# Expert stage of a streaming encoder step: another order of the SyncE loads and of one VectorE addition

## What was changed

SyncE's hand-written prologue, loop and epilogue become one loop body, `loads(i, k)`, for the steps e = 0 to 125. Each turn waits for `low_u(e)` and loads u of block e + 2, waits for `weigh(e)` and loads w of block e + 2, and waits for `low_v(e)` and loads the next v. Before, a prologue loaded u of blocks 2 and 3 and w of block 2, and the loop took in turn: u of block e + 3 (after `low_u(e+1)`), the next v (after `low_v(e-1)`), w of block e + 2 (after `weigh(e)`). In VectorE's odd steps `add_turn(q, 1)` goes from in front of `add_row(0)` to behind `low_a`. The number and the size of the loads and all of the arithmetic stay.

```diff
--- before.py
+++ after.py
@@ -2116,28 +2116,18 @@
                 load_v(0, 0)
                 load_v(0, 1)
 
-                sp.wait_ge(ul_ready, 1)
-                load_u(2, 0)
-                sp.wait_ge(ul_ready, 2)
-                load_u(3, 1)
-                sp.wait_ge(p_ready, 1 + 1)
-                load_w(2, 0)
-
-                with sp.Fori(0, NKEY // 2 - 2) as i:
-                    for k in (1, 2):
-                        e = i * 2 + k
-                        sp.wait_ge(ul_ready, e + 2)
-                        load_u(e + 3, k - 1)
-                        sp.wait_ge(vl_ready, e)
-                        load_v(i + 1, k - 1)
-                        sp.wait_ge(p_ready, e + 1 + 1)
-                        load_w(e + 2, k % 2)
-                for e in (NKEY - 3, NKEY - 2):
-                    sp.wait_ge(vl_ready, e)
-                    load_v((e + 1) // 2, (e + 1) % 2)
-                    if e + 2 < NKEY:
-                        sp.wait_ge(p_ready, e + 1 + 1)
-                        load_w(e + 2, e % 2)
+                def loads(i, k):
+                    e, s = i * 2 + k, k
+                    sp.wait_ge(ul_ready, e + 1)
+                    load_u(e + 2, s)
+                    sp.wait_ge(p_ready, e + 1 + 1)
+                    load_w(e + 2, s)
+                    sp.wait_ge(vl_ready, e + 1)
+                    load_v(i + 1, s)
+
+                with sp.Fori(0, NKEY // 2 - 1) as i:
+                    loads(i, 0)
+                    loads(i, 1)
 
             @block.gpsimd
             def _(pool):
@@ -2275,10 +2265,10 @@
                         low_v(e - 1, 1 - s)
                     dve.wait_ge(w_in[s], 16 * (i * 2 + k // 2 + 1))
                     weigh()
+                    add_row(0)
+                    low_a()
                     if k % 2 and not first:
                         add_turn(q, 1)
-                    add_row(0)
-                    low_a()
                     add_row(1)
                     add_early()
```

## What the kernel has to compute

```python
h = jnp.einsum('nd,nhkd->nhk', xb, u[idx]).astype(jnp.float32)
a = (jax.nn.gelu(h) * g).astype(xb.dtype)
return jnp.einsum('nhk,nhkd->nd', a, v[idx])
```

## The kernel as it stood

| | |
|---|---|
| median of 3 runs (lowest to highest) | 4571.93 us (4570.19 to 4583.81) |
| the profiled execution's own time | 4570.19 us |
| span of the profile | 4568.3 us |
| PE busy over the span | 76% |
| VectorE busy | 69% |
| DMA engines' mean rate over the span | 229 GB/s |
| granted TensorE clock, mean | 0.812 |

### One profiled run, no edit

How to read it: one execution, slowest core, us unless ns; L and a number is a source line. 1 busy time by engine, 2 the same in 40 slices (tenths; PEclk the granted TensorE clock), 3 DMA queues, 4 the chain that set the end, 5 groups by cost and what they waited for, 6 DMA issues and landing times. The chain is left out here.

```text
span 4568.3 us, 47457 instructions
## 1 busy us (share of the span) xinstructions
PE 3461.7 (76%) x15093; PEld 2695.8 (59%) x15093; DVE 3171.1 (69%) x5667; ACT 1132.0 (25%) x2139; POOL 1418.5 (31%) x1124
## 2 busy tenths in 40 slices
PE   5878874288768869768355636636999999999996
PEld 4655354267635557533244636625888888888885
DVE  3231118665567866556577499976999999999997
ACT  2222121111111211111011115533333333333333
POOL 0000000035444555435465104422333333333331
PEclk8956987699856655578687668867999999999998
DMA  3412210278788777678877302249999999999995
GB/s 120 134 44 101 92 56 1 90 229 296 266 260 283 240 248 254 210 267 268 304 249 242 103 10 79 78 125 336 360 360 357 353 357 362 358 361 361 362 357 216
DMA packets 405065, 1044.45 MB, mean 229 GB/s; under 512 B 42416, under 2 KB 157232, under 8 KB 371632
## 3 DMA queue, kind: packets, MB, share of 16 engines
q0 software_dynamic: 147520, 672.07, 41.6%
q1 hardware_dynamic: 237968, 361.25, 22.6%
q10 hardware_dynamic: 19440, 9.44, 0.7%
HBM read 971.22 MB, written 72.48 MB: 228 GB/s over the span
## 5 line engine op out<-in xcount | busy, mean ns | idle before, releaser
L111 POOL DMA_INDIRECT row<-in_peer_u_rows,gidx x384 | 484.9, 1263 | 721.6 <-DVE row L136 473.7
L136 DVE SCALAR_TENSOR_TENSOR row<-row,gx 128x1024 f32<-128x1024 f32 x384 | 463.5, 1223 | 156.2 <-DMA row<-in_peer_u_rows,gidx 143.8
L2325 PE MATMUL exp_h<-exp_xh,exp_uh 128*128 128x512 f32 x1024 | 401.6, 392 | 59.8 <-DVE exp_xl L2293 55.5
L139 DVE SCALAR_TENSOR_TENSOR H<-row,coef,H 128x1024 f32<-128x1024 f32 x256 | 326.2, 1284 | 151.8 <-DMA row<-in_peer_v_rows,gidx 139.3
L111 POOL DMA_INDIRECT row<-in_peer_v_rows,gidx x256 | 310.1, 1211 | 308.6 <-DVE H L139 253.8
L2326 PE MATMUL exp_h<-exp_xl,exp_uh 128*128 128x512 f32 x1024 | 400.9, 392 | 0.0
L2327 PE MATMUL exp_h<-exp_xh,exp_ul 128*128 128x512 f32 x1024 | 400.5, 391 | 0.0
L122 POOL DMA_INDIRECT late_row<-in_peer_v_rows,gidx x128 | 121.7, 951 | 845.4 <-DVE H L2261 844.2
L2149 POOL DMA_INDIRECT exp_uv<-in_peer_uv,gidx x256 | 341.5, 1334 | 133.0 <-issue 76.5
L2249 DVE SCALAR_TENSOR_TENSOR exp_uv<-exp_uv,exp_gx 128x1024 f32<-128x1024 f32 x256 | 312.9, 1223 | 44.5 <-DMA exp_uv<-in_peer_uv,gidx 43.0
L2255 DVE SCALAR_TENSOR_TENSOR H<-exp_uv,exp_coef,H 128x1024 f32<-128x1024 f32 x256 | 327.6, 1279 | 0.0
(11 more groups left out here) (475 smaller groups left out, 7706.2 us busy)
## 6 DMA issues: line engine op xcount, KB each, us to landing
exp_u<-in_peer_u SPq DMA_DIRECT2D x128, 512.0 KB, 8.6
exp_v<-in_peer_v SPq DMA_DIRECT2D x128, 512.0 KB, 8.9
s_w<-btop_tile_w SPq DMA_DIRECT2D x4, 8192.0 KB, 30.5
exp_w<-s_w SPq DMA_DIRECT2D x128, 256.0 KB, 9.0
aproj_w<-in_w_in SPq DMA_DIRECT2D x16, 1024.0 KB, 5.3
bproj_w<-in_w_in SPq DMA_DIRECT2D x16, 1024.0 KB, 8.8
out_z<-bproj_zs SPq DMA_DIRECT2D x48, 256.0 KB, 5.0
out_z<-aproj_zs SPq DMA_DIRECT2D x24, 256.0 KB, 2.1
```

Source lines behind the costliest of these rows:

```text
L111: pool.indirect_dma_start(out=K["row"][n % RING][:, :], out_offset=None, in_=self.I["peer_u_rows"] if n < NU else self.I["peer_v_rows"], i ...
L136: dve.scalar_tensor_tensor(out=row[:, :], in0=row[:, :], scalar=1.0, in1=K["gx"][:, tile, :], op0=ALU.mult, op1=ALU.mult, accum_out=K["hs" ...
L139: dve.scalar_tensor_tensor(out=K["H"][:, tile, :], in0=row[:, :], scalar=K["coef"][:, tile, e:e + 1], in1=K["H"][:, tile, :], op0=ALU.mult ...
L2325: pe.matmul(hp[s][:, 0:MD], uh[s][:, n, :], xh[:, n, :], start=(n == 0), stop=False)
```

## Forecast, written ahead of the run

PE was taken to set the pace at 10.9 us a step, with VectorE and the DMA engines nearly full too. 4570.2 + 188 for the late u + 2 for the moved addition gave 4760 us, range 4640 to 4940.

## On the chip

The edit cost 3.9% of the run time.

| | before | after |
|---|---|---|
| median | 4572.40 us (4 runs) | 4753.87 us (4 runs) |
| lowest to highest | 4570.19 to 4583.81 | 4751.22 to 4759.20 |
| profiled execution, time / span | 4570.19 / 4568.3 us | 4745.61 / 4743.7 us |

The ratio is 1.0393, with a 95% interval of 1.0373 to 1.0413: slower by 181 us. The forecast was 4760.

The account below looks back on a forecast made before the run.

Parts of the forecast that it names:

- Which load is late: SyncE's loads in the expert stage: v and w go out as before, only u moves, 13.7 us later, behind v.
- The sum: Expert stage: u of blocks 3 to 127, 125 turns of 12.4 in place of 10.9 us, 188 us more.
- the ring: `low_v`, u's issue and landing, `high_u`, `low_u`, next `low_v`: L + 5.31 us, hidden under 10.91, expected 12.4.
- How the landing came about: One step in bytes: 2.5 us to first byte, queues share 2.6 us, bytes out at 7.0, landing 7.8 after `low_v`.
- tail: Landing's wait for the slowest of 16 DMA engines: 2.7 us in the kernel before, 0.8 taken for the changed one.
- L: Time from u's issue to its landing: 8.6 us median before, 7.1 forecast, change hidden if under 5.6.
- The addition: `add_turn(q, 1)` in odd steps starts 1.8 us later: costs about 2 us once alone, nothing under the ring.
- PE and its clock: PE in the expert stage: idle about 1.5 us a step, mostly ahead of `exp_turns` in odd steps, clock near 1.00.
- the rival's cheap case: Clock falls at PE's stops: 1.7 us a pair, paid from 3.0 spare; staying at 0.75 gives 5020, chance 4%.
- That the pair lands like a transfer by itself: v and u land 5.3 us after v's issue, the ring is 10.1, all hidden: 4572 to 4576 us, chance 7%.
- No thinning: L stays at 8.6 or goes to 8.9, the ring 13.9 to 14.2 us: 4945 to 4983 us, chance 16%.

Follow-up runs that it names:

- 1.14 us out of the way: The whole change, with VectorE doing `low_v` ahead of `dot(1)`: 4759.40 us, ratio 1.0397.
- 0.6 us into the way: The whole change, with VectorE doing `weigh` ahead of `low_v`: 4766.21 us, ratio 1.0419.
- large gathers halved: The whole change, with the two large gathers of a step fetching 512 KB each in place of 1024, part of the result left out: 4620.16 us, ratio 1.0105.
- gathers first: The whole change, with GpSimd fetching the single row of a step behind the two large gathers in place of ahead of them: 4606.47 us, ratio 1.0087.
- gathers first, 1.14 us out of the way: The kernel gathers first, with VectorE doing `low_v` ahead of `dot(1)`: 4580.10 us, ratio 1.0023.
- gathers first, `weigh` ahead: The kernel gathers first, with VectorE doing `weigh` ahead of `low_v`: 4674.83 us, ratio 1.0225.

## Review

### Why the prediction was right, and where it missed

**Which load is late: right.** v goes out as before, u 0.6 to 0.9 us behind v and a step later, and w right behind u. The timeline after shows it, and the loads alone carry the loss (4750.77).

**The sum: right in its result.** 1.5 us a step were forecast, 1.36 are measured; 4760 against 4753.87. The landing was put at 7.1 and is 6.8. SyncE took 0.6 to 0.9 us from v to u where 0.5 had been taken. From the end of `low_v` to u's issue that makes 0.85, so the rest of the ring is 0.85 + 4.64 = 5.5 in place of 5.31, and 6.8 + 5.5 = 12.3.

**How the landing came about: wrong, and its size right by luck.** This is the step that failed. The prediction took 2.5 us from a load's issue to its first byte, let gathers and loads share the engines for 2.6 us, and added a tail of 0.8 us. What the changed kernel does is mostly take turns. Its queues in 3606 to 3611 and then in 3613 to 3616:

```profile
q0 software_dynamic: 296, 1.78, 92.9%
q1 hardware_dynamic: 1, 0.00, 0.0%
```

```profile
q1 hardware_dynamic: 413, 0.99, 94.6%
q0 software_dynamic: 6, 0.01, 0.7%
```

q0 moves 356 GB/s alone, and then q1 has the engines. The prediction had taken the 270 of the earlier trace rows as q0's pace alone, although the engines were only 74.4% busy with it there.

The trace's records of single DMA packets, over all steps between 3200 and 4400 us, tell the rest. Medians in us; the first three columns are counted from v's issue:

| kernel | v's first byte | last byte of u | u landed | L |
|---|---|---|---|---|
| the whole change | 2.2 | 7.1 | 7.4 | 6.8 |
| 1.14 us out of the way | 3.0 | 8.3 | 8.7 | 8.0 |
| 0.6 us into the way | 1.5 | 6.3 | 6.7 | 6.0 |
| large gathers halved | 1.1 | 6.1 | 6.5 | 5.7 |
| gathers first | 1.0 | 6.1 | 6.4 | 5.7 |
| gathers first, 1.14 us out of the way | 2.0 | 6.7 | 7.1 | 6.4 |
| gathers first, `weigh` ahead | 1.0 | 5.3 | 5.6 | 5.0 |

- A load's first byte comes 1.0 us after its issue where the gathers do not fill the engines (q0 has 58% and 11% of their time between issue and first byte in the two kernels with 1.0), and not 2.5. In the 2.5 us read from the earlier trace rows the rest is a wait in which 0.54 MB of gathers moved. In the change the first byte takes 2.2 us, and q0 keeps the engines 97% busy in the meantime.
- The two queues share little: 0.2 MB of q0's move between v's first byte and u's last, where the sum had 0.6.
- The sum counted v and u, 1.05 MB. In the same time 0.2 MB of w move as well, 1.28 MB in all.
- The tail, from u's last byte to its landing, is 0.4 us, not 0.8, and in the kernel before 0.7 where the sum took 2.7.

Counted from the end of `low_v`, the sum has the bytes out at 7.0 us and the landing at 7.8; measured are 7.2 and 7.6. The sharing and the tail were too long, w's bytes were missing, and these made up for each other. The experiments with halved and with moved gathers show what stood in front of u: the clump of gathers of the same stretch. That v's 512 KB in front matter was right, but they count in a ring of two steps: 1.3 us off the way to the landing is 0.65 us off the step.

**The ring as landing + 5.31 us: right as a sum, wrong as a cause.** It adds up in each of these kernels, but the landing was treated as given. It is tied to VectorE's step through the gathers: they go out when `add_early` is done, so VectorE's whole step is in the loop and not only the piece from `low_u` to `low_v`. First gather to landing are 14.5 us, and landing to the gather after next 10.1 us, over two steps (the expectations of the later runs had these as 14.2 and 10.4, from medians of the places in the step). Changing the order inside VectorE's step leaves that sum alone, which is what the pair of runs with 1.14 us less and 0.6 us more showed (5 us and 12 us); an earlier trigger shortens it, which gave 147 us.

**The addition: right that it is small, mis-sized.** 2 us once were forecast, 8 to 19 us measured alone, 0.1 us a step. VectorE did move ahead against PE, but the room between the gelu and the bank is no wider than its jitter. In the changed kernel it is hidden, as forecast (4750.77 without it).

**PE and its clock.** The forecast had 1.5 us of idle time a step, most of it as one stop in odd steps; it is one stop a pair, 98 us in 1200, and 1200 - 1102 = 98 us are all of PE's idle time, or 1.0 us a step. The other 0.3 to 0.4 us went mostly into slower matmuls. Two windows, the first around a stop of 2.7 us that ended at 3588.5, the second just behind:

```profile
3584.50:3589.20 4.70, 1.97 (x9) 1.35 (x8) 4.70 (x6) 1.17 (x4) 0.00 (x0) 1.00 1.00 339
3589.90:3593.40 3.50, 3.50 (x10) 2.69 (x9) 2.78 (x4) 0.00 (x0) 1.98 (x2) 0.51 0.81 293
```

Ten matmuls in 3.5 us at 0.51, the 1.2 GHz level, as in the earlier trace rows. The trace's clock record has 17 such stretches of 3.4 us in the 1200 us, 58 us at that level, which is 29 us of PE's time or 0.3 us a step. The stops just before them lasted 2.0 to 3.2 us. It is paid out of idle time: the rival's cheap case. The Trainium skill ("TensorE: Matmul & The Clock Gate", section "HAM oscillation — how this bites in real kernels") says that waits which recur take the clock down time and again; the trace agrees for 17 of the 48 stops. It does not for the others: the clock stayed full after stops of up to 3.06 us.

**The rivals.** That the pair lands like a transfer by itself was the one on the other side, and decided at L = 5.6. Without the clump in front, with all the bytes, L is 5.7 and the pair lands 6.4 us after v's issue. So its condition did not hold in the changed kernel, where that is 7.4, and its price of 5.3 was 1.1 us too low: the kernel with the gathers moved still takes 11.2 us a step and 4606 us, not 4572 to 4576. The Trainium skill ("DMA: Bandwidth & Descriptors", section "Measured (HBM→SBUF, 128 partitions, SWDGE, issued from GpSimd)") has 6.15 us for 1 MB, and it counts the time in which the DMA engines are busy. Counted that way, from v's first byte to u's landing, the trace of the kernel with the gathers moved has 5.4 us for 1.29 MB, 0.7 us less than the page; from issue to landing it is the 6.4, with 1.0 us of waiting for the first byte in it. "No thinning" (13.9 us) did not come: the pace of all queues fell from 359 to 320 GB/s and L with it.

**What stays open.** By which rule the engines pass from one queue to the other. In the kernel before both move in the same stretch, although there too u's first byte comes only 3.1 us after its issue with 0.9 MB of gathers in between; in the changed one they take turns. And why the landing, with the gathers moved, still gives way by about half of an edit (5.7 to 6.4 and to 5.0). The table shows where: the shorter way puts gathers in front of v again (first byte at 2.0 in place of 1.0), the longer one has the same first byte and 0.05 MB of gathers beside the loads in place of 0.3. No run isolates either.

### What to carry to other kernels

A load may go out late as long as its landing has room; give the slip in its order a number and follow the ring that it closes to its first instruction again. Here the slip was 13.7 us and the room 10.7: in the kernel before the load of 3605.74 landed at 3614.34, and `low_u` would have taken it at 3604.35 + 2 x 10.91 = 3626.17, `high_u` and its hand-overs 1.14 us earlier. Then ask of each duration in that ring what it depends on: a DMA's time to landing is the one that moves, and here another queue's trigger set it. When a shorter way does not shorten the step, the ring runs through something else; find the quantity that stayed the same across the runs.

### What the hardware showed that was not expected

- Gathers alone ran at 356 GB/s over 5 us in the changed kernel, and at 270 in 2 us of the kernel before, where they were nearly the only ones too but kept the engines only 74.4% busy. The second was no limit of theirs.
- With u issued first, at 3606.82, q1 moved nothing in 3607 to 3610 while q0 had 95.3% of the engines' time. With the gathers out of the way a load's first byte came 1.0 us after its issue, in over 100 steps within 0.05 us. So it is the other queue's backlog that such a load waits for first.
- DMA engines that are 89% busy on the mean, at 320 GB/s where they reach 359 in the kernel before, are still in the loop that sets the step.
